# Rotary partner rows and cumulated gates: moved by transfers in place of products with constants

## What was changed

In layer 0 and 1 of the first block, the rotary partner rows (8 rows at four places of the 128) are copied from `raw` into the cleared destination in `qk` by four transfers that ScalarE issues behind the eviction; VectorE multiplies them by the sines in place and waits for the transfers. The rows outside the rotary part hold zeros from one clearing of `qk` on GpSimd at the start. The cumulated gates are stored to DRAM and read back broadcast over 128 partitions by two transfers that GpSimd issues; their places in the list are behind the first and the second projection of bqk, and the four transposes follow the second. The second block's rotary embedding stays with products.

```diff
--- before.py
+++ after.py
@@ -375,7 +375,7 @@
                             scale=HD ** -0.5 if i == 0 else 1.0, layer=l)
 
         def rope_turn(h, i, raws=raws):
-            group("swap", raw=raws[i], dst=("qk", 2 * h + i), ring=i, table=0)
+            steps.append(("rope", dict(raw=raws[i], dst=2 * h + i, ring=i)))
 
         def rope_two(h):
             rope_raw(h, 1)
@@ -403,20 +403,22 @@
         def cum_log(l=l):
             group("F", slab("bf", layer=l), K=KD, dst=("cumlog", 0), layer=l)
 
-        def cum_groups(l=l):
-            for h in range(4):
-                group("spread_cum", head=h)
+        def cum_turned():
             group("turn_cum")
-
-        jobs.append((cum_groups, 0.5, 0))
 
         def bqk(c, i, l=l):
             group("F", slab("bqk", c0=256 * i + 128 * c, layer=l), K=KD, dst=("qk", 2 * c + i),
                   scale=HD ** -0.5 if i == 0 else 1.0, layer=l)
 
+        def bqk_first(i, l=l):
+            bqk(0, i)
+            steps.append((("cum_out", "cum_in")[i], l))
+
         for c in range(2):
             for i in range(2):
-                jobs.append((lambda c=c, i=i: bqk(c, i), 1, 4 * (c + 1)))
+                jobs.append(((lambda c=c, i=i: bqk(c, i)) if c else lambda i=i: bqk_first(i), 1, 4 * (c + 1)))
+            if c == 0:
+                jobs.append((cum_turned, 0.1, 0))
 
         def cqk(c, i, l=l):
             group("F", slab("cqk", c0=256 * i + 128 * c, layer=l), K=KD, dst=("qk", 4 + 2 * c + i),
@@ -836,7 +838,7 @@
         count[key] = count.get(key, 0) + 1
         return count[key]
 
-    hT_groups, tile_groups, norms = [], {}, 0
+    hT_groups, tile_groups, norms, turned_by_product = [], {}, 0, 0
     slot, values, cums, seen = {}, {}, {}, {}
     ffups, resid2, turned_norm, ups = [], {}, {}, {}
     last_gate, done, order, parts_of = None, {}, [], {}
@@ -868,7 +870,7 @@
             if dst[0] == "raw":
                 gr["raw_free"] = count.get("swap", 0)
             if kind == "swap":
-                gr["nth"] = nth("swap")
+                gr["nth"] = turned_by_product = nth("swap")
                 slot[dst] = ("rot", gr["nth"])
                 gr["tg_gate"] = last_gate
             if kind == "F" and dst[0] not in ("raw", "cumlog"):
@@ -877,14 +879,12 @@
                 values[(dst, gr["tile"])] = arg
             if dst[0] == "cumlog":
                 gr["nth"] = nth("cumlog")
-            if kind == "spread_cum":
-                cums[gr["head"]] = arg
-                gr["nth"] = count["cumlog"]
             if kind == "turn_cum":
                 cums["turn"] = arg
+                gr["nth"] = count["cumlog"]
             if kind == "gate":
                 gr["nth"] = nth("gate")
-                gr["tg_rot"] = count.get("swap", 0)
+                gr["tg_rot"] = turned_by_product
                 gr["last_gate"] = last_gate
                 if gr["first"]:
                     last_gate = ("group", arg)
@@ -918,6 +918,10 @@
                 gr["chunks_low"] = [parts_of[(gr["src"], k)] for k in range(gr["K"])]
             gr["slots"] = dict(slot) if kind.startswith("hg_") else None
             gr["vals"] = dict(values) if kind.startswith("hg_") else None
+        elif op == "rope":
+            arg["nth"] = nth("swap")
+            slot[("qk", arg["dst"])] = ("rot", arg["nth"])
+            groups[arg["raw"]]["rope"] = arg
         elif op == "early":
             groups[arg]["early_hT"] = list(hT_groups)
         elif op == "split_x":
@@ -949,7 +953,7 @@
             if vkey:
                 it["values"] = [values[(vkey, t)] for t in range(it["tile"] + 1)][-2:]
             if kind == "B":
-                it["cums"] = [cums[h], cums["turn"]]
+                it["turned_cum"] = cums["turn"]
     return y_ready
 
 
@@ -1120,6 +1124,7 @@
 
         acts_high = [x_[:, c, :] for x_, n in ((early_high, EARLY), (xh["hT"], 8), (xl["hT"], 6)) for c in range(n)]
         whole = {"y": y, "ya": y[:, 0:4, :], "yb": y[:, 4:8, :], "oc": oc, "mix": mix}
+        cum_rows = nc.dram_tensor("cum_rows", (DEPTH, 4, S), F32, kind="Internal").ap()
         x_spill = nc.dram_tensor("x_spill", (S, D), F32, kind="Internal").ap()
 
         def cn(name):
@@ -1155,6 +1160,8 @@
         rot_done = sem("rotated")
         gate_ln, gate_min, gate_sig, gated = sem("gate_ln"), sem("gate_min"), sem("gate_sigmoid"), sem("gated")
         cum_ln, cum_done = sem("cum_ln"), sem("cum_done")
+        cum_stored, cum_spread = sem("cum_stored"), sem("cum_spread")
+        partner_in, qk_cleared = [sem("rope_partner_in%d" % i) for i in range(2)], sem("qk_cleared")
         scores_full, soft1_done, exp_done = sem("scores_full"), sem("soft1_done"), sem("exp_done")
         soft2_done, stick_done = sem("soft2_done"), sem("stick_done")
         turned, turned_out, pv_done = sem("turned"), sem("turned_out"), sem("pv_done")
@@ -1304,7 +1311,7 @@
 
 
         ffup_group = [gr["g"] for gr in groups if gr["kind"] == "ffup"]
-        n_swaps = sum(gr["kind"] == "swap" for gr in groups)
+        n_swaps = sum(gr["kind"] == "swap" for gr in groups) + sum(op == "rope" for op, _ in steps)
         sig_group = [gr["g"] for gr in groups if gr["kind"] == "sigmoid"]
         last_hgrn = max((gr["g"] for gr in groups if gr["kind"] == "hg_out"), default=None)
         n_gated = sum(gr["kind"] == "gate" and not gr["first"] for gr in groups)
@@ -1389,8 +1396,16 @@
                     pool.dma_start(lam_in[:, i, :], a[name][l].partition_broadcast(P)).then_inc(lam_loaded, 16)
 
             lambdas(0)
+            nc.gpsimd.memset(qk[:, :, :], 0.0).then_inc(qk_cleared, 1)
             for op, arg in steps:
-                if op == "group" and arg == table_group:
+                if op == "cum_out":
+                    pool.wait_ge(cum_done, arg + 1)
+                    pool.dma_start(cum_rows[arg], cum).then_inc(cum_stored, 16)
+                elif op == "cum_in":
+                    pool.wait_ge(cum_stored, 16 * (arg + 1))
+                    pool.wait_ge(ln_done, NT * (arg + 1))
+                    pool.dma_start(ckb[:, :, :], cum_rows[arg].partition_broadcast(P)).then_inc(cum_spread, 16)
+                elif op == "group" and arg == table_group:
                     wait_group(arg)
                     pool.dma_start(table_out, table_row).then_inc(table_stored, 16)
                 elif op == "layer" and arg:
@@ -1508,11 +1523,6 @@
                         wait_group(gr["raw"])
                         nc.tensor.matmul(ps[:, :], cn(f"swap{gr['table'] + 1}"), raw[:, gr["ring"], :],
                                          start=True, stop=True).then_inc(group_full, 1)
-                    elif kind == "spread_cum":
-                        pe.wait_ge(cum_done, gr["nth"])
-                        h = gr["head"]
-                        nc.tensor.matmul(ps[:, :], cn("ident")[0:4, h:h + 1].to_broadcast([4, P]), cum,
-                                         start=True, stop=True).then_inc(group_full, 1)
                     elif kind == "bias_table":
                         nc.tensor.matmul(ps[0:4, 0:2 * P], table_in[0:REL_BUCKETS, :], z[0:REL_BUCKETS, 2 * P + S:STAGED_Z],
                                          start=True, stop=True).then_inc(group_full, 1)
@@ -1527,6 +1537,7 @@
                         nc.tensor.matmul(ps[:, 0:P * (t + 1)], shifted[:, t * P:(t + 1) * P], onehot[:, 0:P * (t + 1)],
                                          start=True, stop=True).then_inc(group_full, 1)
                     elif kind == "turn_cum":
+                        pe.wait_ge(cum_done, gr["nth"])
                         for t in range(NT):
                             mm = nc.tensor.transpose(ps[:, 4 * t:4 * t + 4], cum[:, t * P:(t + 1) * P],
                                                      cn("ident")[0:4, 0:4])
@@ -1743,6 +1754,13 @@
                         if gr["raw_free"]:
                             act.wait_ge(rot_done, gr["raw_free"])
                         nc.scalar.activation(raw[:, dst[1], :], ps[:, :], ACT.Copy, scale=gr["scale"]).then_inc(read, 1)
+                        if "rope" in gr:
+                            act.wait_ge(read, use(g))
+                            act.wait_ge(qk_cleared, 1)
+                            for r in (0, 8, HD, HD + 8):
+                                from_ = r + 8 if r % HD == 0 else r - 8
+                                act.dma_start(qk[r:r + 8, gr["rope"]["dst"], :], raw[from_:from_ + 8, dst[1], :])\
+                                    .then_inc(partner_in[dst[1]], 16)
                     elif kind == "F" and dst[0] in plain:
                         if dst == ("qn", 0):
                             act.wait_ge(spilled, 16 * NT)
@@ -1761,8 +1779,6 @@
                     elif kind == "bias":
                         nc.scalar.activation(b_at(gr["head"], gr["tile"]), ps[:, 0:P * (gr["tile"] + 1)], ACT.Copy)\
                             .then_inc(read, 1)
-                    elif kind == "spread_cum":
```

(22 more changed lines are left out.)

## The program it belongs to

```python
def _partial_rope(t, cos, sin):            # ROT_DIM 16 of the 64 columns of a head
    half = ROT_DIM // 2
    x1, x2 = t[..., :half], t[..., half:ROT_DIM]
    r1 = x1 * cos - x2 * sin
    r2 = x2 * cos + x1 * sin
    return jnp.concatenate([r1, r2, t[..., ROT_DIM:]], axis=-1)

for layer in range(DEPTH):                 # DEPTH 2
    proj = jnp.einsum('bsd,de->bse', h, w_in[layer])
    (aq, ak, av, ag, bq, bk, bv, bf, bg, cq, ck, cv, cg) = jnp.split(proj, SPLIT_POINTS, axis=-1)
    qa = _partial_rope(_split_heads(aq, 2 * HA), cos, sin)...
    ka = _partial_rope(_split_heads(ak, 2 * HA), cos, sin)...
    ...
    logf = jax.nn.log_sigmoid(bf + b_forget[layer])
    cum_logf = jnp.cumsum(logf, axis=1).transpose(0, 2, 1)        # 4 heads x 512
    # forgetting attention, head by head:
    logits = q @ k.T * scale + cum_logf[q position] - cum_logf[k position]
    p = softmax(where(causal, logits, -inf))
```

## Where the time went without the edit

| | before |
|---|---|
| time, median of 3 runs | 1905.43 us (1904.97 to 1905.48) |
| profiled execution, its own time | 1907.93 us |
| profiled execution, span | 1906.1 us |
| TensorE matmuls busy | 1741.0 us, 91% |
| VectorE busy | 866.1 us, 45% |
| ScalarE busy | 799.9 us, 42% |
| GpSimd busy | 592.2 us, 31% |
| mean granted TensorE clock | 0.951 |
| weight piece, 512 KB, median from issue to landing | 3.5 to 4.1 us |
| broadcast of `ln_g` to 128 partitions, 512 KB, the same | 4.5 us |

### One profiled run, no edit

How to read it: one execution, slowest core, us unless ns; L and a number is a source line. 1 busy time by engine, 2 the same in 40 slices (tenths; PEclk the granted TensorE clock), 3 DMA queues, 4 the chain that set the end, 5 groups by cost and what they waited for, 6 DMA issues and landing times. The chain is left out here.

```text
span 1906.1 us, 21013 instructions
## 1 busy us (share of the span) xinstructions
PE 1741.0 (91%) x7750; PEld 1319.3 (69%) x7750; DVE 866.1 (45%) x1487; ACT 799.9 (42%) x1512; POOL 592.2 (31%) x291
## 2 busy tenths in 40 slices
PE   7998999799999988899979999888889999999997
PEld 5666666577666665786655777767667788888786
DVE  5442345564433355544795666555437213212402
ACT  2334446533344465334324556555443324444321
POOL 3613212055222120332211233322166324534440
PEclk9998999899989998999999999989889989999999
DMA  5313212034122120332112232322255323332221
GB/s 173 105 34 78 55 45 66 12 89 101 36 67 56 55 78 12 89 92 58 44 47 67 61 89 62 116 67 62 77 194 171 89 67 100 100 96 93 95 81 44
DMA packets 203832, 148.81 MB, mean 78 GB/s; under 512 B 14926, under 2 KB 183506, under 8 KB 203732
## 3 DMA queue, kind: packets, MB, share of 16 engines
q1 hardware_dynamic: 199056, 132.45, 24.5%
q0 software_dynamic: 4528, 14.95, 2.5%
q10 hardware_dynamic: 148, 0.07, 0.0%
HBM read 136.96 MB, written 10.49 MB: 77 GB/s over the span
## 5 line engine op out<-in xcount | busy, mean ns | idle before, releaser
L1432 POOL TENSOR_TENSOR weights_rounded<-weights_raw,weights_rounded 128x1024 fp32r<-128x1024 f32 (+1 forms) x237 | 564.7, 2398 | 1156.8 <-ACT weights_rounded L1970 1156.5
L1503 PE MATMUL proj<-hT_high,weights_rounded 128*128 128x512 f32 (+1 forms) x1904 | 645.2, 411 | 30.1 <-ACT constants L1797 13.2
L1503 PEld LDWEIGHTS proj<-hT_high,weights_rounded 128*128 128x128 f32 x1904 | 373.4, 197 | 124.2 <-issue 28.0
L1503 PE MATMUL proj<-hT_low,weights_rounded 128*128 128x512 f32 (+1 forms) x952 | 381.9, 401 | 0.0
L1970 ACT ACTIVATE weights_rounded<-weights_raw 128x1024 fp32r<-128x1024 f32 (+1 forms) x237 | 233.7, 1007 | 114.0 <-DMA weights_raw<-in_w_ffn_down 59.2
L1499 PE MATMUL proj<-weights_rounded,hT_high 128*128 128x512 f32 (+1 forms) x640 | 201.4, 391 | 25.4 <-DVE branches_low L2453 16.7
L1503 PEld LDWEIGHTS proj<-hT_low,weights_rounded 128*128 128x128 f32 x952 | 187.9, 197 | 39.0 <-issue 3.1
L1499 PEld LDWEIGHTS proj<-weights_rounded,hT_high 128*128 128x128 f32 x640 | 121.1, 193 | 53.5 <-issue 15.7
L1626 PE MATMUL score<-qk 64*128 64x256 f32 (+3 forms) x256 | 81.7, 507 | 18.5 <-ACT E L1832 10.1
L1669 PE MATMUL attn_out<-probs_T,V 128*64 128x128 f32 (+1 forms) x560 | 87.9, 291 | 0.0
L1655 PE MATMUL turned_probs<-constants,probs 128*128 128x128 f32 x320 | 60.9, 291 | 24.5 <-ACT probs_T L1860 24.5
(11 more groups left out here) (473 smaller groups left out, 2791.9 us busy)
## 6 DMA issues: line engine op xcount, KB each, us to landing
weights_raw<-in_w_in SPq DMA_DIRECT2D x113, 512.0 KB, 4.1
weights_raw<-in_w_out SPq DMA_DIRECT2D x24, 512.0 KB, 3.8
weights_raw<-in_w_ffn_gate SPq DMA_DIRECT2D x22, 512.0 KB, 3.8
weights_raw<-in_w_ffn_up SPq DMA_DIRECT2D x22, 512.0 KB, 3.8
weights_raw<-in_w_ffn_down SPq DMA_DIRECT2D x22, 512.0 KB, 3.5
gates<-constants POOLq DMA_DIRECT2D x24, 256.0 KB, 2.9
weights_raw<-gates SPq DMA_DIRECT2D x24, 256.0 KB, 3.3
weights_raw<-in_w_in SPq DMA_DIRECT2D x20, 256.0 KB, 3.2
```

The costliest lines, as they stand in the source:

```text
L1432: nc.gpsimd.tensor_tensor(piece_view(WR, p, "raw"), piece_view(WF, p, "raw"), piece_view(WR, p, "high"), ALU.subtract).then_inc(w_low, 1)
L1503: mm = nc.tensor.matmul(ps[:, on], w_[:, c0:c0 + P], x_[:, k, on], start=first, stop=last)
```

## Expected

TensorE was taken to bound both layers of the first block. Rotary products 17 us plus gates' gaps 26 us made 43 us; with some 5 us off, 1905.4 - 39 = 1866 us, range 1858 to 1882 us.

## Measured

Run time stayed within half a per cent, down by 0.47%.

| | before | after |
|---|---|---|
| time, median | 1905.43 us (5 runs, 1903.7 to 1906.83) | 1896.84 us (5 runs, 1888.33 to 1901.46) |
| ratio to before | | 0.9953, 95% interval 0.9936 to 0.997 |
| profiled execution, own time and span | 1907.93, 1906.1 us | 1901.46, 1899.6 us |
| TensorE matmuls busy | 1741.0 us | 1725.0 us |
| VectorE busy | 866.1 us | 881.8 us |

The change made the kernel faster by 9 us of 1905, where 39 us were forecast. TensorE lost 16 us of busy time, but the span of the profiled execution fell by only 6.5 us, so the rest came back as waiting. The profiled execution is the slowest of the five.

A forecast was written before the change was run, and what follows sets the result against it.

The forecast's parts named there:

- the sum: Whole kernel: 17 us from rotary products plus 26 us from the gates' gaps, 43 us, less some 5 us; 1905.4 - 39 = 1866 us.
- The gap around the gates: Spreading of gates, layers 0 and 1: TensorE's gap closes but for 0.3 us of turning; 2 x (11.25 - 0.3 + 2) = 26 us.
- The sixteen rotary products: First block, products with the swap constant: 32 matmul records, 17.2 us busy without idle ahead, counted as 17 us gained.
- Landing times are hidden: Rotary transfers: landings of 3 to 5 us hidden, as at least one projection of some 9 us precedes a head's first scores.
- Issue by ScalarE, lateness of VectorE and the rest: Some 5 us off: `qk` clearing, ScalarE issuing 64 transfers, VectorE waiting for partner rows, the 1 MB broadcast perhaps landing late.
- The strongest way to the other side: Rows land after 6 us, sixteen turns each push a softmax 3 us, broadcasts 5 us late per layer: 58 us, 1920 us; slower 0.03.
- The clearing of `qk` delays the first weights: Start of kernel: clearing on GpSimd delays the first roundings of weights; part of the some 5 us taken off.

## Afterwards

### Why the prediction was wrong

The main cause of the small gain is that each of its two halves lost something that the sum left out. In the rotary half, the products were replaced by transfers that cost as much as the products had: with this half alone the kernel took 1.0006 of the time before, and with neither products nor transfers 0.9895. The gates' half gained, but its new place in the list moved the attention items (one head, 128 queries) against the projections: alone it took 0.9914, and with the items back between their old projections 0.9829. The whole change took 0.9953, and 0.9848 with the items in their old order.

Point by point:

- **The gap around the gates is 11.25 us in each layer, with 2 us lost to half clock behind it: right.** In the kernel after, TensorE is busy for 26.00 of 26 us in the first of these stages, at a granted clock of 1.00, that is 2.4 GHz, where the clock had stood at 0.77 on average over the 22 us of it before. With the old order of items the gap brought 13.15 and 13.10 us, for 2 x 12.95 forecast.
- **The sixteen rotary products cost 17 us on the path: right in mechanism and nearly in size.** Without them and without their transfers the kernel was 20 us faster by the medians, and 17.1 us ahead at the end of layer 1.
- **Landing times are hidden, as a projection of some 9 us stands between a turn and its first scores: this step failed.** A turn is VectorE's three passes over one group of queries or keys, which ScalarE has evicted. A projection takes 5.4 us here (the evictions of the first two start at 56.17 and 61.61 us before the change). Where VectorE waited for the rows, its pass began 4.1 to 5.9 us behind the end of the eviction, in the first turn 5.5 us (56.87 to 62.38 us), and the three passes of the turn still follow. So the landing was late already for the scores of the same head: TensorE waited for the turn itself 4.4 us in layer 0 and 2.3 us in layer 1, and before the change not at all. (2.4 of the 4.4 us are also there without any transfers.) Other work is held too, as the trace shows: VectorE waits at the turn, the softmax of another item stands behind the turn in its order, ScalarE's exponential waits for that, and the next eviction waits for the buffer that the turn must free. By the medians the wait for landing is worth 13 us: it is the distance between eight unused transfers that nobody waits for, which held ScalarE as long as the real ones (0.9938), and the four real ones (1.0006). By the times within one execution of each it is 8 us in the two rotary stretches, so the size is less sure than the wait. With the turn of the keys one projection later and the same transfers, 7 us of it came back (0.997 for 1.0006).
- **Issue by ScalarE, lateness of VectorE and the rest cost 5 us together: mis-sized.** Four issues hold ScalarE for some 2.6 us at each of the sixteen turns. Unused transfers of the same length cost 8 us (0.9938 against 0.9895, with intervals that overlap a little). The way it goes is ScalarE's exponentials: in the rotary stretches of the two layers TensorE waited for them 2.5 and 3.4 us without transfers, 6.2 and 7.1 us with the unused ones, and 6.5 and 6.0 us with the real ones, so these waits come with the issue and not with the landing. Issue and landing together are 21 us (1.0006 against 0.9895) against the 5 us that were taken off.
- **That the place of the gates' work in the list has a price: not seen at all.** The sum took the gap out of the timeline and left everything else where it was. The list is woven by weights: the old job of weight 0.5 stood ahead of the projections for the forgetting attention's queries and keys and let an attention item through. Now one projection more runs ahead of the items, and one item more is left for the end of the layer, where no projection stands between the items. The projections did come 18 to 20 us earlier in the middle of layer 0, and the last gate's eviction led by 14.07 us, but the end of the layer only by 7.57 us. From that eviction to the end of the layer it took 75.8 us before, 82.3 us in the change, with ten items in place of nine, and 75.7 us in the change with the old order; in layer 1 it is 77.1, 84.4 and 77.1 us. These two ends are 13.9 of the 16.1 us by which the two orders differ at the end of layer 1. TensorE's granted clock in that end of layer 0 was 0.86 with ten items and 0.93 with nine. Ahead of the last gate's eviction TensorE's longest wait for VectorE's logits grew from 2.6 to 6.3 us and is back at 2.6 us in the old order. By the medians the order is worth 16 us in the gates' half and 20 us in the whole change. How the longer end divides into the item itself and the clock isn't separated.
- **The strongest way to the other side, late partner rows that push softmaxes: right as a mechanism, far too large.** It was priced at 3 us for each turn, with another 10 us for late broadcasts. The sixteen turns lost 21 us with the issue in it, not 48, and the broadcasts nothing: that of layer 0 was issued at 179.74 us and landed 7.2 us later, and its first reader began at 195.7 us; that of layer 1 was issued at 563.0 us and landed 7.0 us later, and its first reader began at 578.9 us.
- **The clearing of `qk` delays the first weights: no.** GpSimd's first rounding began at 7.86 us and at 7.75 us before.
- **The sum itself** is 43 us less some 5 us, which is 38 us and not 39; the slip of 1 us plays no part in the miss.

What stays open: the halves multiply to 0.9914 x 1.0006 = 0.9920, and the change took 0.9953 (0.9936 to 0.997), some 6 us more. At the end of layer 1 the change leads the kernel before by 8.2 us, where the gates alone lead by 17.4 us and the rotary half alone is 2.2 us behind. Part of it lies in the rotary stretch of layer 1, where the change lost 5.1 us and the rotary half alone 2.9 us; TensorE's waits for ScalarE's exponentials in it were 9.8 us in the change and 6.0 us in the rotary half alone. The places of the weight roundings are counted in groups of the list, and groups were removed, so they may have moved; that this is the cause isn't shown, as no run isolates it. The gates in the old order gained 32 us, 6 us more than the gap. In the one execution that was profiled, 4.0 us of that lie in layer 1 behind its third head, and why isn't known.

### What to carry to other kernels

A product of 1 us on the busiest engine is replaced by transfers at no cost only where every engine that waits for the landing has other work ahead of it in its own order: put the wait of the consumer at least one landing time (here 4.1 to 5.9 us from the end of the eviction) behind the eviction, and count the buffers that the waiting consumer keeps. Charge the issue to the engine that issues, here 0.65 us each. Here that was the engine that also evicts; whether another one would have done it more cheaply wasn't tried. When a piece of work is taken out of a woven list, put an empty place where it stood and time that first: here the gates' half gained 32 us with it and 16 us without, so the place was worth half of the gain.

### What the runs showed of the hardware

- **A VectorE pass stood through five passes of GpSimd.** The multiplication of `qk` by the sines, with both inputs in SBUF, took 12.40 us instead of 0.69 us while GpSimd's roundings ran back to back, and it ended 0.6 us behind their last. Before, the first pass of a turn read PSUM and stayed at 0.69 us in all sixteen, and the longest of the others was 2.78 us. The timeline after, GpSimd and VectorE:

```profile
60.08 14.15 POOL L1447 TENSOR_TENSOR weights_rounded<-weights_raw,weights_rounded 128x1024 fp32r<-128x1024 f32 x6
```

```profile
62.38 12.40 DVE L2140 TENSOR_TENSOR qk<-qk,constants 128x512 f32<-128x512 f32 x1 [8.03 <-DMA qk<-raw]
```

  The Trainium skill, "SBUF — State Buffer", section "Who interferes with whom", says that a VectorE instruction with two SBUF inputs contends with a GpSimd instruction that reads SBUF, and calls the pair of ports that the two share an exclusive lock. The trace agrees, and here the wait goes beyond one instruction of GpSimd: between 62.38 and 74.23 us five passes of about 2.4 us each went by. It happened once at this length in the profiled execution; the other fifteen of these passes took 0.68 to 2.76 us. It isn't what gave the saving back: the kernel without transfers has the same pass, 12.35 us long, and is still 20 us faster than the kernel before.

- **The same engine took twice as long to issue a transfer from SBUF to SBUF as one from SBUF to DRAM.** Four of 8 rows of 2 KB held ScalarE's queue for 2.62 us when they went to another place in SBUF, and for 1.31 us when they went to DRAM; eight to DRAM held it for 2.70 us. An experiment that stands in for an issue has to be checked for its length.

- **Small transfers take microseconds to land.** The 8 KB of cumulated gates, issued by GpSimd, landed in 1.7 to 1.8 us. The Trainium skill, "DMA: Bandwidth & Descriptors", section "Anatomy of one DMA — SWDGE (gpsimd) path", puts a fixed cost of about 2 us on each such transfer, most of it the receipt of the write. The trace agrees on the total; no run here shows the share of the receipt. The four transfers of a turn, 16 KB each and issued by ScalarE, took 4.1 to 5.9 us from the end of the eviction to the first use in the twelve turns where VectorE waited for them, of which some 2.6 us are the issue of the four.
